# A pooling mixer without its shift pass, with the first layer's order written out

### Which function is being tuned?

```python
def _adaln(c, w, b):
    m = jax.nn.silu(c) @ w + b
    return jnp.split(m[:, None, :], 6, axis=-1)

def _pool_mixer(h_ext, valid_ext, w_grp, scale, w_out):
    ...
    for g, w in enumerate(POOL_WINDOWS):
        lo, hi = g * POOL_GROUP, (g + 1) * POOL_GROUP
        s = cs[:, POOL_BUF + 1:, lo:hi] - cs[:, POOL_BUF + 1 - w:L + 1 - w, lo:hi]
        n = cv[:, POOL_BUF + 1:] - cv[:, POOL_BUF + 1 - w:L + 1 - w]
        groups.append(s / n[..., None])
    pooled = jnp.concatenate(groups, axis=-1) - hf[:, POOL_BUF:]
    pooled = pooled.reshape(B, T, len(POOL_WINDOWS), POOL_GROUP)
    mixed = jnp.einsum('btgc,gcd->btgd', pooled, w_grp.astype(jnp.float32))
    mixed = mixed.reshape(B, T, D) * scale.astype(jnp.float32)
    return mixed.astype(h_ext.dtype) @ w_out

...
    for i in range(DEPTH):
        sh1, sc1, g1, sh2, sc2, g2 = _adaln(c, w_ada[i], b_ada[i])
        h = _rmsnorm(x, norm_mix[i]) * (1 + sc1) + sh1
        if i % N_MIXERS == 0:
            j = i // N_MIXERS
            h_ext = jnp.concatenate([pool_hist[j].astype(h.dtype), h], axis=1)
            out = _pool_mixer(h_ext, pool_valid, pool_w_grp[j], pool_scale[j], pool_w_out[j])
            new_pool.append(h_ext[:, -POOL_BUF:])
        ...
        x = x + g1 * out
        h = _rmsnorm(x, norm_ffn[i]) * (1 + sc2) + sh2
        ff = (jax.nn.silu(h @ ffn_w_gate[i]) * (h @ ffn_w_up[i])) @ ffn_w_down[i]
        x = x + g2 * ff
```

### Which lines change?

In the pooling mixer VectorE writes the scaled norm straight to hT in bf16, and ScalarE's pass that adds the shift is gone; the shift is added only for the sample tokens and for the 16 last rows that go out. hT's first 16 columns hold zeros while block 0 is pooled, so one scan does what a head scan, a run and a ramp did, and the ramp is applied once for two pieces. The scaled group weights live in tmp, and in layer 0 the group weights come into the place of the last x block. Ada tiles of layer 0 come scale first. Layer 0 is written out step by step; in it the x blocks have other places in the order of loads and ada tiles 20 to 23 are multiplied in the FFN. Layer 2 has no stage between pooling and output projection; the sample tokens' pooling stands at the end of that block's step.

```diff
@@ -227,6 +228,7 @@
 
     order = cfg.order
     ada = {"layer": 0, "next": 0}
+    ada_order = {0: [4, 5, 6, 7, 0, 1, 2, 3] + list(range(8, 24))}
     loaded = set()
...
     early = [("out", 0, t) for t in range(4)] + [("ada", 0, t) for t in range(8, 20)]
-    early += [("gate", 0, 0), ("up", 0, 0)] + [("ada", 0, t) for t in range(20, 24)]
-    early += [("gate", 0, 1), ("up", 0, 1)]
+    early += [("gate", 0, 0), ("up", 0, 0), ("gate", 0, 1), ("up", 0, 1)]
 
     def ada_pop(n=1):
         for _ in range(n):
-            i, t = ada["layer"], ada["next"]
...
@@ -332,8 +332,9 @@
                 p.norm_shift(i, wh, b, c)
                 yield
         def at(b):
-            o = lo if b == order[0] else 0.0
-            return [(root(b), 1, o, o + 0.02), (scaled(b), 8, o + 0.08, 0.85), (shifted(b), 8, o + 0.17, 0.95)]
+            if i % 2 == 0 and wh == 0:
+                return [(root(b), 1, 0.0, 0.02), (scaled(b), 8, 0.08, 0.95)]
+            return [(root(b), 1, 0.0, 0.02), (scaled(b), 8, 0.08, 0.85), (shifted(b), 8, 0.17, 0.95)]
         return at
 
...
@@ -381,11 +382,14 @@
                 if b == order[-1] and g == 3:
                     p.pool_last(i)
                 yield
-            if b == order[0]:
-                p.sample_row(i)
-                p.sample_pool(i)
-                yield
-        return each(lambda b: 10 + (b == order[0]), 0.0, 0.9)(units)
+        return each(10, 0.0, 0.9)(units)
+
+    def samples(i):
+        ada_need(i, 0)
+        p.sample_shift(i)
+        p.sample_row(i)
+        p.sample_pool(i)
+        yield
 
...
@@ -484,7 +488,7 @@
                         p.gate_mul(i, gi, t, fc, b)
                 free(("gate", i, t))
                 free(("up", i, t))
-                ada_ahead(i + 1, 3 if t % 3 else 2)
+                ada_ahead(i + 1, 4 if i == 0 and t == 2 else 3)
...
@@ -508,28 +512,44 @@
 
         return []
 
+    def first_layer():
+        n_a, n_b, pools = norm_a((0, 0)), norm_b(0, 0), pool(0)
+        out, f_a, f_b, g0, g1 = outproj(0), norm_a((0, 1)), norm_b(0, 1), gates(0, 0), gates(0, 1)
+        ada_pop(1)
+        weave(n_a(0))
+        ada_pop(3)
+        weave(n_b(0) + [(ada_part(0, 1), 1, 0.9, 1.0)])
+        weave(pools(0) + within(n_a(1), 0.3, 1.0))
+        ada_pop(3)
+        weave(within(n_b(1), 0.0, 0.4) + within(pools(1), 0.4, 1.0) + within(n_a(2), 0.3, 1.0))
+        p.fold_scale(0)
+        weave([(samples(0), 1, 0.0, 0.0)] + within(n_b(2), 0.0, 0.4) + within(pools(2), 0.4, 1.0)
+              + [(fold(0), 4, 0.2, 0.9)])
+        weave(out(0) + n_a(3) + [(ada_part(0, 2), 2, 0.8, 1.0)])
+        weave(out(1) + within(f_a(0), 0.0, 0.6) + within(n_b(3), 0.0, 0.4) + within(pools(3), 0.4, 1.0) + within(n_a(4), 0.6, 1.0)
+              + [(ada_part(0, 5), 5, 0.1, 1.0)])
+        weave(out(2) + f_a(1) + within(f_b(0), 0.0, 0.5) + within(n_b(4), 0.1, 0.5) + within(pools(4), 0.5, 1.0)
+              + [(ada_part(0, 1), 1, 0.0, 0.0)] + within(g0(0), 0.6, 1.0))
+        weave(out(3) + f_a(2) + within(f_b(1), 0.0, 0.55) + within(g1(0), 0.1, 0.5) + within(g0(1), 0.6, 1.0))
+        weave(out(4) + f_a(3) + within(f_b(2), 0.0, 0.5) + within(g1(1), 0.0, 0.5) + within(g0(2), 0.5, 1.0))
+        weave(within(g1(2), 0.0, 0.5) + f_a(4) + within(f_b(3), 0.0, 0.5) + within(g0(3), 0.5, 1.0))
+        weave(g1(3) + f_b(4))
+        weave(g0(4))
+        weave(g1(4))
+
     plan.start()
     p.start()
-    for t in range(8):
+    for t in ada_order[0][:8]:
         load(("ada", 0, t))
     p.condition()
     plan.pool(0)
     p.pool_prep(0)
-    ada_pop(8)
-    before = later
+    before = None
     for i in range(cfg.DEPTH):
         n1 = [before, norm_a((i, 0)), norm_b(i, 0)]
         n2 = [outproj(i), norm_a((i, 1)), norm_b(i, 1), gates(i, 0), later, gates(i, 1)]
         if i == 0:
-            weave(norm_a((0, 0))(0))
-            weave(norm_b(0, 0)(0))
-            p.fold_scale(0)
-            weave(pool(0)(0) + [(fold(0), 4, 0.0, 0.7)])
-            weave(norm_a((0, 0))(1))
-            held = {0: 0, 1: 0, 2: 1, 3: 2, 4: 2}
-            stages = [norm_a((0, 0), 0.6), lambda b: norm_b(0, 0)(b) if b else [], lambda b: pool(0)(b) if b else [],
-                      outproj(0), norm_a((0, 1)), norm_b(0, 1, 0.5), gates(0, 0, 0.6), gates(0, 1)]
-            pipeline(stages, lambda k, b: max(k + b + held[b] - 2, 0), (2, 3, 4))
+            first_layer()
         elif i % 2 == 0:
             plan.pool(i)
             p.pool_prep(i)
@@ -540,7 +560,8 @@
             early.extend([("gate", i, 0), ("up", i, 0), ("gate", i, 1), ("up", i, 1)])
             p.fold_scale(i)
             once = lambda b: [(fold(i), 4, 0.0, 1.0)] if b == order[0] else []
-            pipeline([n1[0], lambda b: n1[1](b) + once(b), n1[2], pool(i), later] + n2)
+            past = lambda b: [(samples(i), 1, 0.95, 1.0)] if b == order[0] else []
+            pipeline([n1[0], lambda b: n1[1](b) + once(b), n1[2], lambda b: pool(i)(b) + past(b)] + n2)
         else:
             plan.gmlp(i)
...
@@ -600,8 +620,6 @@
             self.use(region, "cc", self.sg.cond_new, 0)
 
     def pool(self, i):
-        for region in ("R2a", "R2b"):
-            self.use(region, ("scaled", i), self.sg.acc, "fold", i, 3)
...
@@ -797,8 +817,7 @@
     ccs = R2[:, 0:8 * (1 + NS)].rearrange("p (c n) -> p c n", c=8)
     yT = [hT.rearrange("p c n -> p (c n)")[:, q * 8192:(q + 1) * 8192].bitcast(F32).rearrange(
         "p (c n) -> p c n", c=8) for q in range(2)]
-    grp32 = arena[:, 0:2048].rearrange("p (k n) -> p k n", k=8)
-    scaled = R2.bitcast(BF16).rearrange("p (k n) -> p k n", k=8)
+    scaled = tmp.rearrange("p q n -> p (q n)")[:, 0:1024].bitcast(BF16).rearrange("p (k n) -> p k n", k=8)
     hist = arena[:, 3584:3584 + NHIST]
     wsum = {g: arena[:, o:o + 1024].rearrange("p (j n) -> p j n", j=2) for g, o in ((1, 0), (2, 1024), (3, 2048))}
...
@@ -847,11 +866,19 @@
 
     xb = [of_block(xT, b) for b in order]
 
+    def grp32(i):
+
+        where = arena[:, 0:2048] if i else xT[:, 8 * blocks[-1].c0:8 * blocks[-1].c0 + 2048]
+        return where
+
...
@@ -1105,11 +1135,6 @@
                 w.wait_ge(*sg.wk_new.at("mix", i, c // 2, b + 1))
             act.activation(out=hT[:, c, blk.p0:blk.p0 + blk.n_p], in_=tmp[:, q, blk.off:blk.n], func=AF.Identity,
                            bias=sh, scale=1.0).then_inc(*sg.h_new.up(i, wh, c, b))
-            if i % 2 == 0 and wh == 0 and b == order[-1]:
-                if c == 0 and i >= 2:
-                    w.wait_ge(*sg.out_np.at(i - 2))
-                act.activation(out=hlast[:, c, :], in_=tmp[:, q, blk.n - 16:blk.n], func=AF.Identity,
-                               bias=sh, scale=1.0).then_inc(*sg.h_new.up("last", i, c))
 
         def fold_copy(i, g):
...
@@ -1199,14 +1224,37 @@
             w.wait_ge(*sg.t_new.at(i, wh, "s1"))
             dve.tensor_tensor(out=t16[:, :, :], in0=t16[:, :, :], in1=Amod[:, i % 2, wh, :, 1:17],
                               op=ALU.mult).then_inc(*sg.t_new.up(i, wh, "s2"))
+            if not pool_mix(i, wh):
+                sample_shift(i, wh)
+
+        def sample_shift(i, wh=0):
             w.wait_ge(*sg.t_new.at(i, wh, "s2"))
             w.wait_ge(*sg.mod_new.at(i, 3 * wh))
-            if i or wh:
-                w.wait_ge(*sg.h_new.at(*((i, 0) if wh else (i - 1, 1)), "s"))
             if wh and i % 2 == 0:
                 w.wait_ge(*sg.out_ns.at(i))
+            elif i or wh:
+                w.wait_ge(*sg.h_new.at(*((i, 0) if wh else (i - 1, 1)), "s"))
             dve.tensor_tensor(out=hs32[:, :, :], in0=t16[:, :, :], in1=mod[:, i % 2, 24 * wh:24 * wh + 8, 1:17],
                               op=ALU.add).then_inc(*sg.hs_new.up(i, wh))
+
+        def norm_last(i, b, r):
+            n = blocks[b].n
+            for past in x_written(x_of_norm((i, 0)), 7, b):
+                w.wait_ge(*past)
+            w.wait_ge(*sg.mod_new.at(i, 0))
+            if i >= 2:
+                w.wait_ge(*sg.out_np.at(i - 2))
+            dve.tensor_tensor(out=hlast[:, :, :], in0=xb[b][:, :, n - 16:n],
+                              in1=rstd[:, r, n - 16:n].unsqueeze(1).broadcast_to([128, 8, 16]),
+                              op=ALU.mult).then_inc(*sg.last_new.up(i, 0))
+            w.wait_ge(*sg.last_new.at(i, 0))
+            dve.tensor_tensor(out=hlast[:, :, :], in0=hlast[:, :, :],
+                              in1=Amod[:, i % 2, 0, :, 0:1].broadcast_to([128, 8, 16]),
+                              op=ALU.mult).then_inc(*sg.last_new.up(i, 1))
+            w.wait_ge(*sg.last_new.at(i, 1))
+            dve.tensor_tensor(out=hlast[:, :, :], in0=hlast[:, :, :],
+                              in1=mod[:, i % 2, 0:8, 0:1].broadcast_to([128, 8, 16]),
+                              op=ALU.add).then_inc(*sg.last_new.up(i, 2))
 
         def norm_scale(i, wh, b, c):
...
@@ -1218,9 +1266,18 @@
             if blk.sample and c == 0:
                 sample_norm(i, wh, b, r)
             A = Amod[:, i % 2, wh, c, :]
```

(103 more changed lines are left out.)

### What did one profiled run look like?

How to read it: one execution, slowest core, us unless ns; L and a number is a source line. 1 busy time by engine, 2 the same in 40 slices (tenths; PEclk the granted TensorE clock), 3 DMA queues, 4 the chain that set the end, 5 groups by cost and what they waited for, 6 DMA issues and landing times.

```text
span 2646.5 us, 44007 instructions; the slowest of 8 cores (2634.8 to 2646.5 us)
## 1 busy us (share of the span) xinstructions
PE 2484.8 (94%) x15860; PEld 1434.2 (54%) x15860; DVE 1185.0 (45%) x2416; ACT 748.5 (28%) x1405; POOL 137.9 (5%) x264
## 2 busy tenths in 40 slices
PE   2689999999999999999987999999999999999998
PEld 1345555455665555555533555555566655555554
DVE  2773332324776524223279524223277653322427
ACT  2574101012532710110155710110154163011014
POOL 1000000000000000000100000000100000000000
PEclk9889999999999999999988999999999999999999
DMA  9834426244014142541411232531411231122103
GB/s 199 169 76 80 73 41 99 46 72 72 12 21 82 33 72 45 99 73 33 86 28 26 49 72 42 102 74 33 82 33 25 41 56 34 32 49 43 38 9 129
DMA packets 47090, 163.79 MB, mean 62 GB/s; under 512 B 4864, under 2 KB 11136, under 8 KB 45952
## 3 DMA queue, kind: packets, MB, share of 16 engines
q0 software_dynamic: 37440, 136.33, 29.6%
q1 hardware_dynamic: 9440, 24.64, 2.9%
HBM read 288.42 MB, written 10.68 MB: 113 GB/s over the span
## 4 chain that ended last, share of the span: by engine, by line
PE 86%; DVE 5%; DMA 3%; ACT 3%; issue 2%; DVEq 0%; POOL 0%; ACTq 0%; POOLq 0%
PE ps L1011 23%; PE ps L1017 23%; PE ps L1029 22%; PE ps L1002 6%; PE ps L954 4%; PE ps L987 4%; DMA wsl<-t_ada 2%; PE ps L904 2%; DVE tmp L1224 1%; PE ps L892 1%; DVE arena L1299 1%; DVE wk L1375 1%; DMA wsl<-t_down 1%; DVE xT L1239 1%; ACT sq L1077 0%
## 5 line engine op out<-in xcount | busy, mean ns | idle before, releaser
L1011 PE MATMUL ps<-hT,wsl 128*128 128x512 bf16 (+3 forms) x3520 | 687.1, 338 | 1.6 <-ACT hT L1106 1.2
L1017 PE MATMUL ps<-hT,wsl 128*128 128x512 bf16 (+3 forms) x3520 | 686.1, 338 | 0.0
L1029 PE MATMUL ps<-wk,wsl 128*128 128x512 bf16 (+3 forms) x3520 | 647.1, 342 | 16.0 <-DMA wsl<-t_down 14.5
L1416 DVE TENSOR_TENSOR wk<-ps,sq 128x512 bf16<-128x512 f32 (+3 forms) x440 | 257.7, 588 | 899.6 <-PE ps L1017 856.3
L1152 ACT ACTIVATE sq<-ps 128x512 bf16<-128x512 f32 (+3 forms) x440 | 224.3, 513 | 1375.4 <-PE ps L1011 1366.5
L1239 DVE SCALAR_TENSOR_TENSOR xT<-ps,mod,xT 128x512 f32<-128x512 f32 (+2 forms) x640 | 409.9, 641 | 299.7 <-PE ps L1029 240.0
L1029 PEld LDWEIGHTS ps<-wk,wsl 128*128 128x128 bf16 x3520 | 347.2, 99 | 292.5 <-issue 27.5
L1017 PEld LDWEIGHTS ps<-hT,wsl 128*128 128x128 bf16 x3520 | 344.2, 98 | 269.8
L1011 PEld LDWEIGHTS ps<-hT,wsl 128*128 128x128 bf16 x3520 | 342.6, 98 | 269.2 <-issue 3.2
L1002 PE MATMUL ps<-wk,wsl 128*128 128x512 bf16 (+3 forms) x1280 | 253.9, 345 | 8.9 <-DVE wk L1318 8.7
L1077 ACT ACTIVATE sq<-xT 128x512 bf16<-128x512 f32 (+3 forms) x360 | 184.7, 537 | 183.9 <-PE ps L904 127.1
(11 more groups left out here) (72 smaller groups left out, 773.4 us busy)
## 6 DMA issues: line engine op xcount, KB each, us to landing
wsl<-t_ada POOLq DMA_DIRECT2D x96, 512.0 KB, 11.8
wsl<-t_gate POOLq DMA_DIRECT2D x44, 512.0 KB, 7.3
wsl<-t_up POOLq DMA_DIRECT2D x44, 512.0 KB, 9.3
wsl<-t_down POOLq DMA_DIRECT2D x44, 512.0 KB, 10.1
wsl<-t_out POOLq DMA_DIRECT2D x16, 512.0 KB, 10.4
xT<-xt SPq DMA_DIRECT2D x2, 2048.0 KB, 14.7
wsl<-t_v POOLq DMA_DIRECT2D x8, 512.0 KB, 10.0
wsl<-t_u POOLq DMA_DIRECT2D x8, 512.0 KB, 8.6
```

Of the source, the lines that this page charges most:

```text
L1011: ins = pe.matmul(ps[:, pg, 0:n], wcols(("gate", i, t))[:, k, fc * 128:(fc + 1) * 128], hT[:, k, span(b)], start=k == 0, stop=k == 7)
L1017: ins = pe.matmul(ps[:, pu, 0:n], wcols(("up", i, t))[:, k, fc * 128:(fc + 1) * 128], hT[:, k, span(b)], start=k == 0, stop=k == 7)
L1029: ins = pe.matmul(ps[:, p, 0:n], wrows(tile)[:, kk % 2, oc * 128:(oc + 1) * 128], wk[:, kk, span(b)], start=kk == 0, stop=kk == nk - 1)
L1416: dve.tensor_tensor(out=wk[:, wc, span(b)], in0=ps[:, banks.place.get(("up", i, t, fc, b), 0), 0:n], in1=sq[:, sq_ring.place.get(("silu", ...
```

### How fast was the old version?

| what | value |
| --- | --- |
| median of three runs | 2648.6 us (2647.49 to 2876.11) |
| profiled execution, its own time | 2648.11 us |
| span of the slowest core (core 1) | 2646.5 us |
| spans of all cores | 2634.8 to 2646.5 us |
| mean granted TensorE clock, core 1 | 0.980 |
| TensorE busy | 2484.8 us (94%) |
| VectorE busy | 1185.0 us (45%) |
| ScalarE busy | 748.5 us (28%) |

### What did the forecast say?

The prediction took TensorE, busy for 94% of the span, to bound the kernel nearly everywhere. It summed 22 us from the first layer and 8 us from layer 2's head to 30 us saved, so 2618 us, from 2594 to 2642.

### Did it help?

The kernel now needs 0.79% more time.

The changed kernel is slower: its two comparable runs took 2667.60 and 2670.72 us against 2647.49 to 2648.82 us before, a ratio of 1.0079 with a 95% interval from 1.0049 to 1.0108. (Runs in which the cores of a die held a lower clock are left out of every ratio here, so the medians over all runs are not used.) The forecast was 2618 us, from 2594 to 2642.

The account below looks back on a forecast made before the run.

Parts of the forecast that it names:

- the opening: First layer: TensorE waits for modulation tiles there; 22 us saved, about half of the 59 us of these waits.
- the head of layer 2: From 1360 to 1405 us: dropping the shift and the empty stage wins back 8 of TensorE's 15.7 us idle.
- TensorE bounds the kernel nearly everywhere: Whole kernel: TensorE is busy for 94% of the span, so only its idle time in two places can be won.
- Block 0's norm needs four modulation tiles, not eight: First layer's opening: the first wait, 37.1 us for eight tiles, ends some 15 us earlier, which alone only moves work forward.
- The two later waits for modulation tiles: First layer, near 111 and 120 us: waits of 7.2 and 15.0 us, 22 us together, shrink.
- the 59 us of waits: First layer: TensorE's waits for modulation tiles, 37.1, 7.2 and 15.0 us; about half was to be saved.
- the way to the other side: First layer: x loads and four tiles moved into the FFN stall TensorE; 15.0 us wait doubled, no gain elsewhere, 2664 us.

### Why was the prediction wrong?

The kernel got 0.8% slower (2667.6 and 2670.7 us against 2648.6) where a gain to 2618 us was forecast. The main cause is two waits made by small order changes around the idea (to drop the shift pass), not by the idea. A request for modulation tiles that counts turns held back the first norm: with that one condition dropped, the median core of the changed kernel went from 2658.9 to 2632.0 us. And the FFN's new pace of modulation tiles made one weight tile of its first down-projection group (a down tile) late in each of layers 0, 1 and 2: with two modulation tiles instead of three ahead of that group it went to 2642.7 us, and that pace alone put into the old kernel made it 0.47% slower. With both put right (the request dropped, the shift tiles beside block 1's norm and the gate tiles beside the folding of the group weights, and two modulation tiles ahead of that group) the kernel took 2617.5 to 2619.7 us. That is the forecast number, but by luck and not by its sum: the opening gave 24.0 us and the head of layer 2 3.4 us, where 22 and 8 were forecast, and the 24.0 us did not come from shorter waits (below).

- *TensorE bounds the kernel nearly everywhere, so only its idle time can be won.* This held. ScalarE lost 48.7 us of work and the kernel was slower all the same; in layer 3, which has no modulation tiles behind it, the stretch from the first down group to the second took 167.5 us before and after.

- *Block 0's norm needs four modulation tiles, not eight, so its wait ends some 15 us earlier.* This is the step that failed. The norm reads four tiles, but the code ahead of it asks `ada_need(0, 1)`, which multiplies tiles until turn 7 is done. With scale first, turns 0 to 7 are scale and shift, so all eight were still awaited. The scale vector was ready at 32.1 us and the norm began at 51.9, 2.0 us later than the 49.9 of the kernel before; with the request dropped it began at 33.6, 16.3 us earlier than before. The diff changed the order of the tiles and left the counter that walks through them, and the prediction took the intent of the order for its effect.

- *The two later waits for modulation tiles, 22 us together, shrink, and the first layer saves 22 us.* They did disappear, but a wait of 31.6 us stood at 51 us instead. The four extra turns taken early shifted every later batch by four, so that the mixer's gate tiles, which are first read at the residual addition, were awaited ahead of block 1's norm. VectorE was idle for 18.8 and 17.8 us ahead of the two norms, and all that is behind them started later: the first output projection at 112.9 us where it started at 72.1 before. The term of 22 us saved came out as 5.6 us lost; with the request dropped it is 20.5 us saved against the kernel before (248.2 to 227.7 us), and with the shift and gate tiles moved as well 22.3. That the size agrees is partly luck: the 22 us were set as about half of the 59 us of waits, and those waits did not shrink by it: the chain held 54.9 us of waits for modulation tiles with the request dropped, and 76.2 us with both losses put right. What differs in the traces is that VectorE pooled during them (busy for 60.7 of the first 100 us with both put right, 45.7 before and 31.1 in the changed kernel). No run tries the new order with the shift pass kept, so how much of the mended opening the dropped pass is worth stays open.

- *The FFN's pace.* It had no term in the sum. The prediction named the four tiles that move into layer 0's FFN, as the way to the other side, and its 2664 us for a stall came near to the measured time, but by luck, as the cause was another: the pace went from two to three ahead of the first down group in every layer with modulation tiles. The weight slots are eight and are taken in turn. Counting back eight loads from the fourth down tile one meets, with two modulation tiles between, a modulation tile that was read long ago, and with three the gate tile that is being read. Its load was then issued 26 us behind the third, when that gate tile's last matmul had ended (the trace names the gate matmuls as the releaser), and TensorE stood 2.6 to 5.8 us for it, by core and layer. The mean granted clock of the 15 us around that wait was 1.00 before and 0.89 after on the slowest core: part of them ran at 1.2 GHz instead of 2.4. That made 5.5 to 6.1 us in each of three layers, less 1.2 us on average given back in the next group: 14 us of the 19.5 us by which the median core fell back. With four extra tiles kept in layer 0 but two at that place, the wait was gone. The Trainium skill says in Perfetto Trace Analysis, section Optimization Strategy, that the same gap repeating on the engine that should be saturated can mean that there is not enough SBUF or PSUM for the next tile, by buffer count or tile size. The traces agree in so far as the late tile waited for its slot: six gaps of 25.9 us in all on the slowest core, where there had been three of 14.5. Here the order of the loads was enough to take three of them away, with the same eight slots.

- *The head of layer 2 gives 8 of its 15.7 us of idle TensorE.* The direction held and the size was 2.7 us. With the empty stage alone put back this stretch took 3.0 us more, so the rest of the change there, the dropped shift pass on ScalarE among it, was worth nothing measurable. The prediction took out the pooling of one block from what comes before the first gate matmuls, but the stage only changes where TensorE waits. VectorE was busy for 11.35 of 12 us and for 38.3 of the 40 us that follow, and with the stage put back for 77.9 of 80 us, so it sets the pace with or without the stage, and TensorE, now given block 0's output projection a step earlier, stood 12.8 us ahead of it for VectorE. The Trainium skill states in TensorE: Matmul & The Clock Gate, section The mechanism, that matmuls start and end strictly in program order; the trace agrees, since the remaining down matmuls of block 4, which did not need that result, started only when the 12.8 us were over, while with the stage put back the first twelve of them ran right behind those of block 3, at 1388 us.

- *The range.* Its upper end, 2642 us, left no room for a loss, because the opening and layer 2 were taken as sure gains and only their size as open; the 2664 us that the prediction itself named as the other side lay outside it. The stretches account for the loss: 14.0 us from the FFN, 5.6 from the opening, less 2.7 from layer 2, is 16.9 of the 19.5 us; the rest is spread over stretches that each differ by less than 1 us.

### What carries over to other kernels?

When the order of a list changes, find every counter and request that walks through it by position; a "need" that counts turns is a wait on whatever now stands in those turns. A sum of waits is not what can be saved: the mended kernel waited longer for its tiles and was faster, as other work ran meanwhile. In a rotating set of n buffers, count n loads back from each load that is on the critical path and look at who reads that buffer last: one more small tile in between can tie a load to the matmuls that run now. And where another engine sets the pace, as VectorE at the head of layer 2, taking work from a third engine or handing TensorE its work earlier moves the wait and hardly the end.

### What did the runs show of the hardware?

The granted clock fell in the opening of the changed kernel on some cores, and no cost of it shows there. Windows of the slowest core (core 0): stretch, length, busy us and count of TensorE, its weight loads, VectorE, ScalarE and GpSimd, then granted clock, share of the transfer engines and GB/s.

```profile
20.00:40.00 20.00, 2.42 (x65) 2.15 (x65) 0.60 (x2) 3.21 (x6) 2.11 (x4) 0.54 1.02 238
40.00:60.00 20.00, 1.16 (x32) 1.02 (x32) 8.74 (x19) 0.00 (x0) 1.05 (x2) 0.50 1.03 236
60.00:80.00 20.00, 4.24 (x40) 1.87 (x41) 5.42 (x8) 5.58 (x10) 1.06 (x2) 0.59 1.03 210
...
0.00:300.00 300.00, 199.57 (x1379) 111.28 (x1396) 145.60 (x256) 111.80 (x205) 22.52 (x46) 0.86 0.61 117
```

The same first 300 us on core 4:

```profile
0.00:300.00 300.00, 202.21 (x1398) 111.64 (x1399) 145.62 (x256) 111.93 (x205) 22.52 (x46) 0.99 0.62 118
```

Core 0 stood near 1.2 GHz from 20 to 80 us; core 4 had 1.00 in each of these three windows. Yet core 0 reached the third gate tile of layer 0 at 254.2 us and core 4 at 253.7 us. In these 60 us TensorE of core 0 was busy for 7.8 us, so what it did at the lower level fits inside its waits for transfers.

The rows from 20 to 80 us also show the transfers full (a share of 1.02 to 1.03) and moving 238, 236 and 210 GB/s, where the kernel before moved 204, 226 and 196 in the same windows, and the opening was still slower. A full transfer row does not say that the tiles that are waited for come first.
